# Weighing gathered expert rows: 128 tokens a slot by diagonals and VectorE, or 8 tokens x 16 experts a slot on four column groups

### What does this kernel compute?

```python
mod = jax.nn.silu(c) @ w_ada + b_ada                     # (1024 -> 6 x 1024), shift/scale/gate twice
h = rmsnorm(x, n2) * (1 + sc2) + sh2
# peer(h): 8 heads, 16 experts a head, out of 16384 rows of 1024 floats
eidx, gate = ...                                          # (token, head, 16) ids and softmax gates
act  = einsum('td,thkd->thk', xb, expert_u[eidx])         # key rows: one dot product each
coef = gate * gelu(act)
out  = einsum('thk,thkd->td', coef, expert_v[eidx])       # value rows: one weighted sum
x = x + g2 * out
```

### Which lines change?

1. The ids of the value rows are turned: a matmul with a layout constant makes a slot 8 tokens x 16 experts (16 tokens x 8 experts in the sample tile's jobs) where it was 128 tokens x 1 expert. Key slots stay as they were.
2. The coefficients are widened, turned in the same way and spread over a stationary tile of 32 columns for each slot. Four value slots, one in each column group of 32 output rows, are weighed together on TensorE, and all 1,088 slots go there; the diagonals on ScalarE and the additions on VectorE are gone. A value buffer is released by its batch of four.
3. A fourth PSUM tile of one bank (`psC`) is for the turns; the background chain has three banks where it had four.
4. The conv state is turned after the first modulation steps, where it was the first step of the chain.
5. The remaining modulation blocks of the first segment stand between its convolution blocks, up to four steps after each, where they stood behind them.
6. An attention item with four banks of scores has its first bank copied to SBUF.

```diff
-NB = 4
+NB = 3
-def on_vector(s, k):
-    return k in ((1, 3, 5, 7, 9, 11, 13, 15) if s < WINDOW else (2, 5, 8, 11, 14))
+def slots_of(s):
+    return (0, 4, 8, 12, 1, 5, 9, 13, 2, 6, 10, 14, 3, 7, 11, 15) if width(s) == TOPK else (0, 2, 1, 3, 4, 6, 5, 7)
+def group_of(s, g):
+    return g // 4 if width(s) == TOPK else g % 4 // 2
+def conv_steps(g):
+    order, mods = [], ada_steps(ADA_FIRST, NADA) if g == 0 else []
+    for b in range(CT):
+        order += [("conv", g, j, CONV_PARTS[b % 3]) for j in CONV_SETS[b // 3]]
+        n = min(len(mods), 4) if b + 1 < CT else len(mods)
+        order, mods = order + mods[:n], mods[n:]
+    return order
-    order = [("state",)]
-    order += ada_steps(0, ADA_FIRST) + [("sk",)]
+    order = ada_steps(0, ADA_FIRST) + [("sk",), ("state",)]
...
-        order += [("conv", g, j, part) for a in CONV_SETS for part in CONV_PARTS for j in a]
-        if g == 0:
-            order += ada_steps(ADA_FIRST, NADA)
+        order += conv_steps(g)
...
             def gather_v(s, k):
                 r = rows_before(s) + k
-                if r - V in on_pe:
-                    pool.wait_ge(v_weighed, on_pe[r - V] + 1)
-                if r - V in on_dve:
-                    pool.wait_ge(v_added, on_dve[r - V] + 1)
+                if r >= V:
+                    pool.wait_ge(v_weighed, (r - V) // 4 + 1)
+                g = slots_of(s)[k]
                 pool.indirect_dma_start(
                     out=vring[:, r % V, :], out_offset=None, in_=io["expert_v"],
-                    in_offset=bass.IndirectOffsetOnAxis(ap=idx[:, s % 4, k:k + 1], axis=0)).then_inc(v_in[r % V], 16)
+                    in_offset=bass.IndirectOffsetOnAxis(ap=idx_v[:, s % 4, g:g + 1], axis=0)).then_inc(v_in[r % V], 16)
...
-            def weigh(r):
+            def turn_coef(s):
+                pe.wait_ge(coef_widened, s + 1)
+                pe.wait_ge(idx_kept, min(s + 2, JOBS))
+                E = width(s)
+                pe.matmul(psC[:, 2 + s % 2, 0:E], coef_wide[:], by_slot[E < TOPK], start=True, stop=True).then_inc(coef_turned, 1)
+            def weigh(s, b):
+                t, r0, slots = s // HEADS, rows_before(s) + 4 * b, slots_of(s)[4 * b:4 * b + 4]
+                if b == 0:
+                    pe.wait_ge(stat_set, s + 1)
...
+                for r in range(r0, r0 + 4):
+                    pe.wait_ge(v_in[r % V], 16 * (r // V + 1))
                 for c in range(2):
-                    last = pe.matmul(psA[:, c * 512:(c + 1) * 512], diag[:, a % DG, :],
-                                     vring[:, r % V, c * 512:(c + 1) * 512], start=first, stop=False,
-                                     skip_group_check=True)
+                    for i, g in enumerate(slots):
+                        q = group_of(s, g)
+                        first = s % HEADS == 0 and b == 0 and q not in [group_of(s, g2) for g2 in slots[:i]]
+                        last = pe.matmul(psA[32 * q:32 * q + 32, c * 512:(c + 1) * 512], stat[:, s % 2, 32 * g:32 * g + 32],
+                                         vring[:, (r0 + i) % V, c * 512:(c + 1) * 512], start=first, stop=False,
+                                         skip_group_check=True)
                 last.then_inc(v_weighed, 1)
...
             for s in range(JOBS + 1):
-                rows = [r for r in range(rows_before(max(s - 1, 0)), rows_before(s)) if r in on_pe]
+                if s < JOBS:
+                    turn_idx(s)
                 pace.up_to(limit(s, 0))
-                for i, r in enumerate(rows):
-                    weigh(r)
-                    pace.up_to(limit(s, min(0.9, (i + 3) / len(rows))))
+                if s:
+                    turn_coef(s - 1)
+                    pace.up_to(limit(s, 0.25))
+                    for b in range(width(s - 1) // 4):
+                        weigh(s - 1, b)
+                        pace.up_to(limit(s, min(0.9, (b + 2) / (width(s - 1) // 4))))
...
+            def widen(dst, src, E):
+                n_t = P // E
+                view = dst[:].rearrange("p (i k) -> p i k", k=E)
+                return dve.tensor_tensor(view, src[:, 0:E].unsqueeze(1).broadcast_to([P, n_t, E]),
+                                         by_token[E < TOPK].unsqueeze(2).broadcast_to([P, n_t, E]), ALU.mult)
+            def set_stat(s):
...
+                dve.wait_ge(coef_turned, s + 1)
...
+                dve.tensor_tensor(stat[:, s % 2, 0:32 * E].rearrange("p (q j c) -> p q j c", j=per, c=32),
+                                  src.unsqueeze(3).broadcast_to(shape),
+                                  by_column[E < TOPK].unsqueeze(1).broadcast_to(shape), ALU.mult).then_inc(stat_set, 1)
...
-                    if s and k < width(s - 1) and on_vector(s - 1, k):
-                        add_row(s - 1, k)
+                    if s and k == STAT_AT:
+                        set_stat(s - 1)
```

More of the change, by code:

```diff
@@ L121, in constants @@
             smask[r, :, SNEW + g * NS:SNEW + (g + 1) * NS] = np.where(ok, 0.0, MASKED)
+    t, p = np.arange(P)[:, None], np.arange(P)[:, None, None]
+    lay = []
+    for k, per in ((TOPK, 4), (TOPK // 2, 2)):
+        n = P // k
+        lay += [t % n == np.arange(n), t // n == np.arange(k),
+                (np.arange(32) == n * np.arange(per)[:, None] + p // k).reshape(P, per * 32)]
     return {
+        "lay": np.concatenate(lay, axis=1).astype(np.float32),
         "rope": rope, "pmask": pmask, "smask": smask, "ident": np.eye(P, dtype=np.float32),
@@ L340, in ada_steps, with conv_blocks @@
     return order
+def conv_steps(g):
[5 more added lines that the diff above has]
+    return order
+def conv_blocks(g):
+    order = []
+    for step in conv_steps(g):
+        if step[0] == "conv":
+            block = ("conv", g, 3 * (step[2] // 3) + CONV_PARTS.index(step[3]))
+            order += [block] if block not in order else []
+        elif step[0] == "ada":
+            order += [("ada", 0, step[1])]
+    return order
 def chain_order():
-    order = [("state",)]
-    order += ada_steps(0, ADA_FIRST) + [("sk",)]
+    order = ada_steps(0, ADA_FIRST) + [("sk",), ("state",)]
     for g in range(SEGS_N):
@@ L403, in weight_blocks @@
         order += [("qkv", g, c) for c in range(QC)]
-        order += [("conv", g, j) for j in range(CT)]
-        if g == 0:
-            order += [("ada", 0, j) for j in range(ADA_FIRST, NADA)]
+        order += conv_blocks(g)
         if prompts(g):
@@ L540, in peer @@
         pick = early_v[:, 7 * D:7 * D + NQ]
+        state = early_v[0:RS, 7 * D + 16:7 * D + 16 + CW]
         ones = early_v[0:1, 6 * D:6 * D + P]
-        diag = n.sb("diag", [P, DG, P])
+        lay = n.sb("lay", [P, 240])
+        by_token = (lay[:, 0:8], lay[:, 152:168])
+        by_slot = (lay[:, 8:24], lay[:, 168:176])
+        by_column = (lay[:, 24:152].rearrange("p (j c) -> p j c", c=32), lay[:, 176:240].rearrange("p (j c) -> p j c", c=32))
+        idx_wide, coef_wide, stat = n.sb("idx_wide", [P, P]), n.sb("coef_wide", [P, P]), n.sb("stat", [P, 2, TOPK * 32])
         xf, acc, gate2, gainf = (n.sb(a, [P, D]) for a in ("xf", "acc", "gate2", "gainf"))
@@ L670, in wait_rows_free @@
                 eng.wait_ge(v_stored[r], 16 * T0[g + 1])
+        raw_items = [(g, it) for g in range(SEGS_N) for it in range(len(attended(g))) if banks_of(g, it) > NB]
         def weighed_before(s):
-            return sum(1 for r in on_pe if r < rows_before(s))
-        def added_before(s):
-            return sum(1 for r in on_dve if r < rows_before(s))
+            return rows_before(s) // 4
         def wait_filled(eng, key):
@@ L796, in _ @@
                     load_block(("qkv", g, c))
[L797 to L801, removed]
+                for key in conv_blocks(g):
+                    load_block(key)
                 for hp in range(2 if prompts(g) else 0):
@@ L935, in background @@
             def background():
+                for step in ada_steps(0, ADA_FIRST):
+                    yield from modulate(*step)
+                yield number["sk",]
+                pe.wait_ge(const_in, 32)
+                dst = opened(("sk",))
+                for i in range(2):
+                    last = pe.transpose(dst[:, i * P:(i + 1) * P], qT[:, 0, i * P:(i + 1) * P], ident[:])
+                last.then_inc(full(("sk",)), 1)
                 yield number["state",]
@@ L941, in background @@
                 last.then_inc(full(("state",)), 1)
[L942 to L948, removed]
                 pe.wait_ge(ones_set, 1)
@@ L968, in background, with modulate @@
                     yield from queries(g)
[L970 to L989, removed]
+            def modulate(name, j):
+                key = (name, j)
+                yield number[key]
+                if name == "ada":
+                    ready(("ada", 0, j))
+                    if j == 0:
+                        pe.wait_ge(cT_done, 1)
+                    dst = opened(key)
+                    wv = slot(("ada", 0, j)).rearrange("p (c m) -> p c m", c=DC)
```

(154 more changed lines are left out.)

78 lines of the change are left out of this document (27 added, 51 removed).

### Where does the old version spend its time?

The page is one execution under the profiler, slowest core; times in us unless marked ns, Lnnn a source line. Parts: engine busy times, 40 slices in busy tenths (PEclk is TensorE's granted clock), DMA queues, the critical chain, the costliest instruction groups (busy, mean ns, idle before and its releaser), DMA issues.

```text
span 3981.9 us, 35759 instructions
## 1 busy us (share of the span) xinstructions
PE 3139.9 (79%) x10446; PEld 1798.9 (45%) x10446; DVE 2903.4 (73%) x6586; ACT 672.8 (17%) x1883; POOL 2237.0 (56%) x2189
## 2 busy tenths in 40 slices
PE   6788999899988897979897666588877755566666
PEld 3575767655544554654453343345444521122222
DVE  1235655677798776678798877768768888888897
ACT  1111121311022210321002221111111200100111
POOL 0012333555566664656666665466557677777775
PEclk9899989999988998989997788789988887788888
DMA  7889788999999998999999999999999999999998
GB/s 257 269 307 339 251 311 309 394 383 407 360 366 368 393 380 332 396 397 403 407 369 375 330 367 369 352 375 390 399 343 406 398 411 409 405 402 409 409 366 321
DMA packets 557276, 1456.72 MB, mean 366 GB/s; under 512 B 51586, under 2 KB 265474, under 8 KB 557058
## 3 DMA queue, kind: packets, MB, share of 16 engines
q0 software_dynamic: 313648, 1142.49, 74.3%
q1 hardware_dynamic: 203956, 267.83, 19.7%
q10 hardware_dynamic: 39480, 44.12, 3.2%
HBM read 1420.69 MB, written 33.57 MB: 365 GB/s over the span
## 4 chain that ended last, share of the span: by engine, by line
DMA 17%; PE 11%; POOL 10%; DVE 8%; issue 5%; SPq 2%; ACT 1%; ACTq 0%; DVEq 0%; POOLq 0%
DMA peer_vring<-in_expert_v,peer_idx 13%; POOL peer_uring L898 5%; POOL peer_vring L908 5%; PE peer_psA L1309 5%; DMA peer_uring<-in_expert_u,peer_idx 2%; DVE peer_uring L2108 2%; DVE peer_acc L2124 2%; DMA peer_w<-keys_turned 1%; PE peer_psB L1222 1%; PE peer_psB L1200 1%; PE peer_psB L1280 1%; SPq L199 1%; PE peer_psB L1092 1%; DMA peer_arena<-in_x_prompt 1%; PE peer_psB L1251 0%
## 5 line engine op out<-in xcount | busy, mean ns | idle before, releaser
L908 POOL DMA_INDIRECT peer_vring<-in_expert_v,peer_idx x1088 | 1112.9, 1023 | 1053.1 <-PE peer_psA L1309 772.9
L1309 PE MATMUL peer_psA<-peer_vring,peer_diag 128*128 128x512 f32 x2336 | 1306.1, 697 | 493.7 <-DMA peer_vring<-in_expert_v,peer_idx 323.5
L2108 DVE CUSTOM_DVE_ANT_0 peer_uring<-peer_uring,peer_psH 128x1024 f32<-128x1024 f32 x1088 | 1318.0, 1212 | 306.6 <-DMA peer_uring<-in_expert_u,peer_idx 301.6
L898 POOL DMA_INDIRECT peer_uring<-in_expert_u,peer_idx x1088 | 1118.4, 1028 | 499.7 <-issue 298.0
L1309 PEld LDWEIGHTS peer_psA<-peer_vring,peer_diag 128*128 128x128 f32 x2336 | 479.7, 219 | 1138.8 <-issue 955.5
L2124 DVE SCALAR_TENSOR_TENSOR peer_acc<-peer_vring,peer_coef,peer_acc 128x1024 f32<-128x1024 f32 x495 | 636.1, 1285 | 89.6 <-DMA peer_vring<-in_expert_v,peer_idx 82.8
L1280 PE MATMUL peer_psB<-peer_w,peer_hT 128*128 128x256 f32 x1152 | 285.5, 405 | 42.1 <-DMA peer_w<-in_w_query 41.3
L1092 PE MATMUL peer_psB<-peer_w,peer_hT 128*128 128x384 f32 (+1 forms) x864 | 291.6, 492 | 1.3 <-issue 0.7
L1280 PEld LDWEIGHTS peer_psB<-peer_w,peer_hT 128*128 128x128 f32 x1152 | 235.7, 207 | 106.0 <-DMA peer_w<-in_w_query 46.1
L1200 PE MATMUL peer_psB<-peer_hT,peer_w 128*128 128x128 f32 (+3 forms) x1152 | 273.3, 396 | 0.5 <-ACT peer_arena L1362 0.5
L1222 PE MATMUL peer_psB<-peer_hT,peer_w 128*128 128x128 f32 (+3 forms) x1024 | 244.7, 398 | 0.0
(11 more groups left out here) (216 smaller groups left out, 2715.5 us busy)
## 6 DMA issues: line engine op xcount, KB each, us to landing
peer_w<-in_w_in SPq DMA_DIRECT2D x64, 1536.0 KB, 16.2
peer_w<-in_w_query SPq DMA_DIRECT2D x32, 1024.0 KB, 17.1
peer_w<-in_w_ada SPq DMA_DIRECT2D x16, 1536.0 KB, 10.8
peer_uring<-in_expert_u,peer_idx POOLq DMA_INDIRECT x1088, 10.4
peer_vring<-in_expert_v,peer_idx POOLq DMA_INDIRECT x1088, 10.3
peer_w<-in_w_o SPq DMA_DIRECT2D x8, 1536.0 KB, 17.8
peer_w<-in_w_conv_o SPq DMA_DIRECT2D x8, 1152.0 KB, 6.5
peer_arena<-mod_rows SPq DMA_DIRECT2D x18, 512.0 KB
```

The source lines that it names most:

```text
L898: pool.indirect_dma_start(out=uring[:, r % U, :], out_offset=None, in_=io["expert_u"], in_offset=bass.IndirectOffsetOnAxis(ap=idx[:, s % 4 ...
L908: pool.indirect_dma_start(out=vring[:, r % V, :], out_offset=None, in_=io["expert_v"], in_offset=bass.IndirectOffsetOnAxis(ap=idx[:, s % 4 ...
L1309: last = pe.matmul(psA[:, c * 512:(c + 1) * 512], diag[:, a % DG, :], vring[:, r % V, c * 512:(c + 1) * 512], start=first, stop=False, ski ...
L2108: dve.tensor_tensor_reduce(uring[:, r % U, :], uring[:, r % U, :], psH[:], 1.0, 0.0, ALU.mult, ALU.add, act_[:, k:k + 1]).then_inc(u_used, 1)
```

### How fast was the old version?

| | before |
|---|---|
| median of three runs | 3985.73 us (3984.68 to 3985.87) |
| the profiled execution, its own time | 3983.74 us |
| its span | 3981.9 us |
| TensorE busy | 3139.9 us (79%) |
| VectorE busy | 2903.4 us (73%) |
| ScalarE busy | 672.8 us (17%) |
| GpSimd busy | 2237.0 us (56%) |
| moved by DMA | 1456.72 MB, mean 366 GB/s |
| of it by the queue of the expert rows | 1142.49 MB |
| chain that ended last | DMA 17%, PE 11%, POOL 10%, DVE 8%, issue 5% of the span |

### What was predicted before the run?

It took saturated DMA as the limit once gathers run, TensorE between 400 and 600 us. Savings of 13 us, perhaps as much again, 15 us and perhaps 20 us were summed to 60 us, giving 3925 us, range 3835 to 4015 us.

### What happened to the run time?

New time over old: 1.0129, so slower.

The changed kernel takes 4035.11 us (median of four, 4025.61 to 4045.43) against 3985.80 us (3984.68 to 3989.63): slower, ratio 1.0129, 95% interval 1.0112 to 1.0145. The profiled execution took 4036.63 us, its span is 4034.8 us.

What follows compares the result with a forecast made beforehand.

Steps and rivals of the forecast that it cites:

- The sign: Whole kernel: faster by over 0.2% given 0.66, within 0.2% 0.09, slower by over 0.2% 0.25.
- Fewer stalls of the value ring later give perhaps 20 us.: Value buffers, after the 400 to 600 us stretch: the gather queue would stall less for them, saving perhaps 20 us.
- the way to the other side: Value buffers freed in fours, three background banks: DMA dry 2 us in each of 72 jobs, 144 us, about 4070 us; slower 0.25.
- The price of narrow products: Weighing on TensorE: 4,352 products of 32 columns at 559 x 0.375 ns come to about 910 us, saving some 400 us.
- Lighter engines buy nothing under saturated DMA: Where gathers keep DMA busy all the time at 380 GB/s: most of TensorE's some 400 us saving lies there, gaining nothing.
- 26 us between 400 and 600 us: TensorE-bound stretch with DMA room: cheaper weighing saves 13 us, VectorE's lighter load, on which the background waits, perhaps as much.
- 15 us from modulation steps placed between the convolution blocks: First segment: modulation blocks between projection blocks hide part of TensorE's 21.8 us wait and of idle DMA share, saving 15 us.

### Why was the prediction wrong?

The forecast was 3925 us, 3835 to 4015; measured were 4035 us, 50 us slower than before. The sign was wrong.

- **Main cause.** VectorE sets the 32-column weights of a job only after its fifth dot product of the next job. The first batch of four value rows waits for them, four of eight buffers stay taken, and the single gather queue stops at the ninth value slot of the job, key rows and all. TensorE's wait for the weights was 332.3 us. Setting them after the second dot product, one constant, took the kernel from 4035.1 to 3968.3 us and that wait to 20.1 us: this lateness cost 67 us, more than the whole loss of 50 us.
- **The step that failed: "Fewer stalls of the value ring later give perhaps 20 us."** I took lighter engines for earlier releases. A release depends on when a row may be weighed, not on how cheap it is. The queue's wait for TensorE rose from 772.9 to 975.3 us. Measured from one gather to the next, the pauses before value slots rose from 814 to 950 us, 136 us or 1.9 us for each of 72 jobs. That is close to the way to the other side that the prediction named (a dry spell of 2 us per job behind a coefficient path over VectorE, TensorE and VectorE, 144 us), which had been given a quarter of the chance. It had the DMA engines run dry, though, and what is measured is pauses of the queue; not all of them reached the end.
- **The price of narrow products: right, and somewhat too dear.** Foreseen were 910 us for all products of 32 columns, by a factor of 0.375 on the price of a full one, which the modulation products showed; measured 801 us, 184 ns against 559, a factor of 0.33. The Trainium skill says in TensorEngine Tiling (Array Packing), "Theoretical Speedup", that a dimension of 32 or less gives up to four tiles and up to four times the speed; here it is 559/184 = 3.0 times, and with only two groups in a batch 559/270 = 2.1 times.
- **Lighter engines buy nothing under saturated DMA: right, but such stretches are no shelter from a loss.** TensorE lost 336 us of work and VectorE 514 us. With the early weights the kernel gained 0.34% over the kernel before; it is 14 us ahead at the 129th dot product, and 3 us at the last one. Yet 36 us of the changed kernel's 52 us at the last dot product were lost in the last 320, where the profile has the DMA engines busy all the time: between 3100 and 3800 us their share is 1.01 in the changed kernel and 1.02 in the kernel before, and they move 396 GB/s against 404 (402 with early weights). The prediction took a full share for the full rate.
- **26 us between 400 and 600 us: not delivered.** TensorE was the limit there, and 13 us were booked for cheaper weighing and as much for VectorE's lighter load. Weighing there fell from 43 to 26.8 us of TensorE as said. Yet the 65th dot product comes at 612 us, where it was at 615, and 5 us of lead had been there at the first. TensorE remained busy 184 of 200 us: at a granted clock of 0.82 in place of 0.90, and with the background on three PSUM banks. Three banks alone, put into the kernel before, cost 13 us, 9 of them by the 65th dot product. A lead of 15 us did build up by the 129th, and was down to 3 us at the 193rd.
- **15 us from modulation steps placed between the convolution blocks: not there.** With those steps put behind the convolution again the changed kernel took 4029.05 us, no slower than with them interleaved.
- **What keeps back more.** Release in fours, put alone on the kernel before, cost 121 us (4105.6 us). With early weights and batches of two the changed kernel took 3978.2 us, no better than in fours (3968.3), since weighing on two groups costs TensorE 1176 us in place of 804; that the price is the reason is argued, as both were changed together. Finer release at an unchanged price of weighing was not tried, nor a larger ring, so what fours cost in the changed kernel stays open, and so does how much of the 67 us late weights would cost without them. That the earlier weights alone turn the sign is measured all the same.
- **The lower clock does not explain the 67 us; what it costs is open.** It fell from 0.88 to 0.80 over the run; with the early weights it stays at 0.805, and the 67 us are back. But it stretches each batch of four, which takes 1.92 us at the faster level and 3.64 us at the slower one. An estimate from the run with early weights: a value slot is issued every 2 x 1.25 us, so the fourth row of a job is issued 7.5 us after the first and lands 10.2 us later; with 3.64 us of weighing the first buffers are free at 21.3 us, where the queue wants one for its ninth slot at 8 x 2.5 = 20 us. With 1.92 us it would be 19.6 us, and no stop. No run changed the clock by itself.

### What carries over to other kernels?

When work is moved to a cheaper engine, follow the buffer and not the work: write down the event that lets the first batch of a stage begin, and count how many slots the producer may run ahead of it; here five dot products on one side stood against eight buffers freed in fours on the other. Where one in-order queue fills two rings, a full ring stalls both. And before a rewrite is judged, shift the place of each new producer in the program by a few steps: here that was one constant and worth 67 us, where the rewrite with the constant set right gained 16 us over the kernel before. The best place is not simply the earliest: with the weights early, weighing the first batch ahead of the background as well brought the kernel back to 4026.1 us.

### What did the runs show of the hardware?

A lighter TensorE ran at a slower clock. Between 3100 and 3800 us the kernel before had it busy 434 us at a mean granted clock of 0.82, the kernel after 292 us at 0.62; with early weights and batches of two, where weighing costs TensorE more, it is busy 414 us and the clock is 0.77 (length, busy times of PE, PEld, DVE, ACT, POOL, clock, DMA share, GB/s):

```profile
3100.00:3800.00 700.00, 434.04 (x838) 174.96 (x836) 594.68 (x1342) 74.77 (x245) 523.19 (x522) 0.82 1.02 404
```

```profile
3100.00:3800.00 700.00, 292.39 (x1351) 101.83 (x1346) 477.95 (x1264) 34.56 (x116) 488.91 (x511) 0.62 1.01 396
```

```profile
3100.00:3800.00 700.00, 413.85 (x1340) 118.14 (x1336) 486.55 (x1299) 31.75 (x109) 490.62 (x519) 0.77 1.02 403
```

The weighing products of that stretch, before and then after (duration in ns, least, median and most):

```profile
L1309 PE MATMUL peer_psA<-peer_vring,peer_diag x630: 592/595/1223, 3099.6 to 3799.3; 128*128 128x512 f32 x158
```

```profile
L1348 PE MATMUL peer_psA<-peer_vring,peer_stat x1035: 589/1061/1063, 3099.0 to 3799.3; 128*32 128x512 f32 x173
```

The median went from 595 to 1061 ns; such a stretch is a mixture of the two levels, 2.4 and 1.2 GHz, and after the change TensorE sat idle before 60 of the 64 batches that begin there, for 6.7 us in the median. The Trainium skill, TensorE: Matmul & The Clock Gate, Part 1, has the clock as a gate that idleness closes to 1.2 GHz and work opens to 2.4; the medians agree, at a ratio of 1061/589 = 1.8 between the median narrow product and the shortest. Two batches of sixteen products in the kernel after, 9 us apart, the first after an idle wait, the second right behind other products:

```profile
3113.24 3.64 PE L1348 MATMUL peer_psA<-peer_vring,peer_stat 128*32 128x512 f32 x16 [5.55 <-DVE peer_stat L2174]
...
3122.28 1.92 PE L1348 MATMUL peer_psA<-peer_vring,peer_stat 128*32 128x512 f32 x16
```

For the first batch of a job all of this time lies between the weights and the release.
